# Gated DeltaNet layer: diagonal blocks of X fetched by one transfer from a padded layout, and the inverses stored between X and its blocks

## Chip, cores and metric

The program runs on the 8 cores of one Trainium2 chip. Each core computes one of 8 batch entries, with no exchange between cores. The metric is device time in microseconds of the slowest core.

## What is computed

One layer, for a sequence of 2048 tokens of width 1024 on each core: RMSNorm, one input projection, then two branches, a gated DeltaNet (8 heads of 128) and a gated short convolution (1024 channels), one output projection, the residual and a final RMSNorm. The part that matters here is the DeltaNet in chunks (cut):

```python
A = jnp.where(strict, jnp.einsum('bhnid,bhnjd->bhnij', k_beta, k) * decay, 0.0)
rhs = jnp.concatenate([v_beta, k_beta * jnp.exp(g)[..., None]], axis=-1)
sol = lax.linalg.triangular_solve(eye + A, rhs, left_side=True, lower=True, unit_diagonal=True)
u = sol[..., :DV]
w = sol[..., DV:]
def step(S, inp):
    qd, w_c, u_c, a_c, ks, gl = inp
    v_new = u_c - jnp.einsum('bhck,bhkv->bhcv', w_c, S)
    o = jnp.einsum('bhck,bhkv->bhcv', qd, S) + jnp.einsum('bhij,bhjv->bhiv', a_c, v_new)
    S = S * jnp.exp(gl)[..., None, None] + jnp.einsum('bhck,bhcv->bhkv', ks, v_new)
    return S, o
```

## The kernel before

The kernel has three stages. The first normalises x and turns it into hT. The second is the DeltaNet. The third is the convolution branch (L732) and the output projection (L747).

The DeltaNet stage works through 32 blocks n, each one head and 512 tokens, which are 4 tiles of 128 tokens. The kernel uses tiles of 128 tokens as its chunks. For each tile it builds a 128x128 matrix X (the matrix A above, transposed and scaled) and must invert the unit triangular matrix I + X. It splits X into 8x8 blocks of 16x16. The 8 diagonal blocks of each tile, 32 for a block n, are inverted on GpSimd, one per partition; the rest follows from these inverses by 128x128 products on TensorE.

The way of X and of the inverses goes through DRAM, since data must change partitions:

- VectorE writes Xf (L1030), 128 partitions with 4 tiles of 128 columns.
- SyncE (its queue is called SP) stores Xf into scr_x (L379), waits until it has landed (L383), and loads the 32 diagonal blocks into Xb (L386), which is 32 partitions of 16x16. That is one DMA for each of the 4 tiles.
- GpSimd computes Xoff (L468) and qc (L495), presets UVb (L475), waits for Xb, and solves in 15 steps of two instructions (L480, L483). A copy (L487) writes the transposed inverse and gives the signal uvb_ok.
- SP stores UVb into scr_uv (L389) and loads it into UVc (L395).
- VectorE spreads UVc over the diagonal of UV (L1066, twice), and TensorE multiplies with it (L645).

When a head ends, GpSimd also zeroes the state S (memset L460) for the next head; in its queue this stands behind the first two solve instructions of a later block. TensorE's scan (L690, L695, L700, L706, L707) needs the zeroed state in L695.

All blocks overlap. Every engine's order is fixed when the program is built: each piece of work is a generator that yields a planned time before its instructions, and play() emits the pieces by planned time. T = 20.0 is the planned distance of two blocks, and BACK = 37.5. Each engine then runs its list in order; semaphores alone decide when. So the planned times set only the order. SP's piece for a block is blocks(n); the load of the decay row Grow (L371) is in decay_rows(n). The scratch tensors, Xb and UVb have two buffers each.

Two lines of blocks(n) can't be said in a sentence:

```python
yield T * n + BACK + 1.7
sp.wait_ge(uvb_ok, n + 1)
```

Since n + 1 has its X store at T * n + 36.8 and its block loads at T * n + 38.8, a planned time of T * n + 39.2 stands behind both.

Of the kernel before, what the change touches and what calls it, by code (L numbers as in the profile page):

```python
# [6 lines left out]
F32 = mybir.dt.float32  # L7
# [16 lines left out]
T = 20.0  # L24
# [5 lines left out]
SOLVE, BACK, DECAYED, SPREAD = 21.5, 37.5, 38.2, 46.2  # L30
# [8 lines left out]
def play(*streams):  # L39

    live = []
    for s in streams:
        at = next(s, None)
        if at is not None:
            live.append([at, len(live), s])
    while live:
        first = min(live, key=lambda e: (e[0], e[1]))
        at = next(first[2], None)
        if at is None:
            live.remove(first)  # L50
        else:
            first[0] = at
# [61 lines left out]
def build_nc():  # L114
    nc = bass.Bass("TRN2", target_bir_lowering=False)
# [22 lines left out]
    y_d = nc.dram_tensor("y", [L, D], F32, kind="ExternalOutput").ap()  # L138

    scr_g = nc.dram_tensor("scr_g", [NU, 512], F32, kind="Internal").ap()  # L140
    scr_x = nc.dram_tensor("scr_x", [2, 128, 512], F32, kind="Internal").ap()
    scr_uv = nc.dram_tensor("scr_uv", [2, 32, 512], F32, kind="Internal").ap()

    es = ExitStack()
# [9 lines left out]
    def sbg(name, shape, dt=F32):  # L154
        return esG.enter_context(nc.sbuf_tensor("s_" + name, list(shape), dt))

    def sem(name):
        return es.enter_context(nc.semaphore(name))
# [63 lines left out]
    Xf = sbg("Xf", [128, 4, 128], F32R)  # L222
    Xb = [sbg(f"Xb{i}", [32, 16, 16]) for i in range(2)]
# [37 lines left out]
    g_out, x_out, uv_out, uv_in = (sem(n) for n in ("g_out", "x_out", "uv_out", "uv_in"))  # L261
    xb_in = [sem(f"xb_in{i}") for i in range(2)]
# [30 lines left out]
    def tok(t):  # L293
        return slice(t * 128, (t + 1) * 128)
# [4 lines left out]
    def wait_full(h, key):  # L299

        b, i = BANKS[key]
        h.wait_ge(full[b], i + 1)

    def wait_read(h, key):

        b, i = BANKS[key]
        h.wait_ge(read[b], i + 1)
# [35 lines left out]
    with nc.Block() as block:  # L343

        @block.sync
        def _(sp):
            sp.dma_start(out=ident[:], in_=ident_d).then_inc(id_in, 16)
            for t in range(NXT):
                sp.dma_start(out=xt[t][:], in_=x_d[tok(t), :]).then_inc(x_in[t], 16)
                if t == 0:  # L350
                    sp.dma_start(out=nwb[:], in_=nw_d.partition_broadcast(128)).then_inc(nw_in, 16)
            for out, in_ in ((ltri[:], ltri_d), (mneg[:], mneg_d), (offm[:], offm_d), (diagm[:], diagm_d),
                             (id16[:].rearrange("p a b -> p (a b)"), id16_d), (gnw[:], gnw_d), (cqw[:], cqw_d), (cw[:], cw_d),
                             (cb[:], cb_d), (alog[:], alog_d.partition_broadcast(128)),
                             (dtb[:], dtb_d.partition_broadcast(128))):
                sp.dma_start(out=out, in_=in_).then_inc(c_sp, 16)
            for t in range(NXT, NT):
                sp.wait_ge(hb_ok, t - NXT + 1)
                sp.dma_start(out=xt[t % NXT][:], in_=x_d[tok(t), :]).then_inc(x_in[t % NXT], 16)
            sp.wait_ge(gt_ok, 1)  # L360
            sp.dma_start(out=scr_g.rearrange("n (t k) -> (n t) k", t=4), in_=gT[:]).then_inc(g_out, 16)
            sp.wait_ge(g_out, 16)

            def decay_rows(n):

                if n >= 2:
                    yield T * (n - 2) + WINDOW + 1.0
                    sp.wait_ge(ec_ok, n - 1)
                else:
                    yield T * (n - 3)  # L370
                sp.dma_start(out=Grow[n % 2][:], in_=scr_g[n:n + 1, :].partition_broadcast(128)).then_inc(gr_in[n % 2], 16)  # L371

            def blocks(n):

                s = n % 2
                yield T * n + 16.8
                wait_read(sp, ("G0", n))
                wait_read(sp, ("G1", n))
                sp.dma_start(out=scr_x[s], in_=Xf[:].rearrange("p t n -> p (t n)").bitcast(F32)).then_inc(x_out, 16)  # L379
                yield T * n + 18.8  # L380
                if n >= 2:
                    sp.wait_ge(uvb_ok, n - 1)
                sp.wait_ge(x_out, 16 * (n + 1))  # L383
                for t in range(4):
                    diag = bass.AP(scr_x.tensor, s * 65536 + t * 128, [[16 * 512 + 16, 8], [512, 16], [1, 16]])
                    sp.dma_start(out=Xb[s][t * 8:(t + 1) * 8], in_=diag).then_inc(xb_in[s], 16)  # L386
                yield T * n + BACK + 1.7
                sp.wait_ge(uvb_ok, n + 1)
                sp.dma_start(out=scr_uv[s], in_=UVb[s][:].rearrange("p a u b -> p (a u b)")).then_inc(uv_out, 16)  # L389
                yield T * n + BACK + 4.0  # L390
                sp.wait_ge(uv_out, 16 * (n + 1))
                if n:
                    sp.wait_ge(uv_ok, 2 * n)
                rows = bass.AP(scr_uv.tensor, s * 16384, [[32, 128], [4096, 4], [1, 32]])
                sp.dma_start(out=UVc[:].rearrange("p t u b -> p t (u b)"), in_=rows).then_inc(uv_in, 16)  # L395

            play(*[f(n) for n in range(NU) for f in (decay_rows, blocks)])

            sp.wait_ge(mix_ok, NU)
            sp.dma_start(out=fnwb[:], in_=fnw_d.partition_broadcast(128)).then_inc(fn_in, 16)  # L400
            for t in range(2):
                sp.dma_start(out=xr[t][:], in_=x_d[tok(t), :]).then_inc(xr_in[t], 16)
            for t in range(NT):
                if t + 2 < NT:
                    if t + 2 >= 3:
                        wait_read(sp, ("o0", t - 1))
                        wait_read(sp, ("o1", t - 1))
                    sp.dma_start(out=xr[(t + 2) % 3][:], in_=x_d[tok(t + 2), :]).then_inc(xr_in[(t + 2) % 3], 16)
                sp.wait_ge(y_ok, t + 1)
                sp.dma_start(out=y_d[tok(t), :], in_=yt[t % 3][:]).then_inc(y_out[t % 3], 16)  # L410
            for i in range(3):
                sp.wait_ge(y_out[i], 16 * len(range(i, NT, 3)))

        @block.gpsimd
        def _(pool):
# [46 lines left out]
            def parts(n):  # L462
                yield T * n + 18.0
                wait_read(pool, ("G0", n))
                wait_read(pool, ("G1", n))
                if n >= 2:
                    wait_full(pool, ("QT", n - 2))
                pool.tensor_tensor(out=Xoff[:, n % 2, :, :], in0=Xf[:].bitcast(F32),  # L468
                                   in1=offm[:].unsqueeze(1).to_broadcast([128, 4, 128]), op=ALU.mult).then_inc(xoff_ok, 1)

                yield T * n + SOLVE
                x, u = Xb[n % 2], UVb[n % 2][:, :, 0, :]
                if n >= 2:
                    pool.wait_ge(uv_out, 16 * (n - 1))
                own.up(pool.tensor_copy(out=u, in_=id16[:]))  # L475
                pool.wait_ge(xb_in[n % 2], 64 * (n // 2 + 1))
                for i in range(15, 0, -1):
                    yield T * n + SOLVE + (16 - i)
                    own.wait(pool)
                    own.up(pool.tensor_tensor(out=tw[:, 0:i, i:16], in0=x[:, 0:i, i:i + 1].to_broadcast([32, i, 16 - i]),  # L480
                                              in1=u[:, i:i + 1, i:16].to_broadcast([32, i, 16 - i]), op=ALU.mult))
                    own.wait(pool)
                    own.up(pool.tensor_tensor(out=u[:, 0:i, i:16], in0=u[:, 0:i, i:16], in1=tw[:, 0:i, i:16],  # L483
                                              op=ALU.subtract))
                yield T * n + BACK
                own.wait(pool)
                pool.tensor_copy(out=UVb[n % 2][:, :, 1, :], in_=u.rearrange("p a b -> p b a")).then_inc(uvb_ok, 1)  # L487
# [14 lines left out]
            for s in "kqv":  # L502
                taps(0, s)
                pool.memset(xp[s][:, 0:3].bitcast(F32), 0.0).then_inc(tail_ok, 1)
            play(*[f(n) for n in range(NU) for f in (heads, weights, gram, parts, decayed)])

            pool.wait_ge(mix_ok, NU)
            for q4 in range(4):
                pool.dma_start(out=wo[:, q4 * 4:(q4 + 1) * 4, :],
                               in_=wout_d.rearrange("(g p) n -> p g n", p=128)[:, q4 * 4:(q4 + 1) * 4, :]).then_inc(  # L510
                    wo_in[q4], 16)
            for c in range(8):
# [6 lines left out]
                for tb in range(4):  # L519
                    n = 4 * c + tb  # L520
# [679 lines left out]
```

## Time and profile before

| what | us |
|---|---|
| median of 3 runs | 1116.8 |
| lowest and highest run | 1112.35 and 1119.12 |
| the profiled execution, its time | 1120.38 |
| its span on the slowest core (core 7) | 1118.6 |
| spans of the 8 cores | 1098.7 to 1118.6 |
| DeltaNet stage on core 7, first X store to last | 87.8 to 710.0 |
| TensorE busy on core 7 | 979.6 |
| GpSimd busy on core 7 | 577.9 |

The time of an execution is its slowest core's span and 1.8 us around it. A row of a timeline gives start and duration in us, engine, line and operation, and in brackets the idle time of the engine before it with what ended it. SPq and POOLq are the queues in which SyncE and GpSimd issue transfers; the duration of such a row is the issue, not the transfer.

### The profile page before, as it was taken

Reading aid. Unit: us, or ns where it says so; the run is one execution under the profiler, and the core shown is the slowest. Engines: PE = TensorE matmul, PEld = TensorE weight load, DVE = VectorE, ACT = ScalarE, POOL = GpSimd, SP = SyncE. Lnnn points to the kernel's source line nnn. Section 1 sums busy time; section 2 is a strip of 40 time slices with the busy share of each in tenths; the row PEclk is TensorE's granted clock in tenths of the full one; section 3 lists DMA queues with packets and bytes.
Section 4 is the critical chain, followed back from the end, with each engine's and each line's share of the span. In section 5 each row is a group of like instructions: output and inputs, shape, how many; then the busy total and the mean of one; then the engine's idle time right before and its main releaser. Section 6 shows DMA issues by size and latency. Waiting matters only on the chain.

```text
span 1118.6 us, 22860 instructions; the slowest of 8 cores (1098.7 to 1118.6 us)
## 1 busy us (share of the span) xinstructions
PE 979.6 (88%) x5445; PEld 636.7 (57%) x5445; DVE 560.5 (50%) x1414; ACT 585.0 (52%) x1122; POOL 577.9 (52%) x1437
## 2 busy tenths in 40 slices
PE   1376898999899999989999999889499999999997
PEld 0243676777676776766777676774244444444443
DVE  2543565565655656546566565534144444533333
ACT  4645567667667676767776767643122222222222
POOL 1205776676776776767777776603234444330000
PEclk9999899899999999989999999858799999999999
DMA  8602323212222122222231222106902222203442
GB/s 204 180 23 45 55 45 51 44 45 49 47 47 58 45 52 44 47 47 48 49 56 46 50 45 51 26 6 132 169 1 38 38 41 39 36 1 131 152 153 110
DMA packets 74718, 71.22 MB, mean 64 GB/s; under 512 B 39744, under 2 KB 56928, under 8 KB 74592
## 3 DMA queue, kind: packets, MB, share of 16 engines
q1 hardware_dynamic: 54032, 48.75, 15.7%
q0 software_dynamic: 20560, 21.01, 13.0%
q8 instruction: 52, 0.85, 0.3%
q14 instruction: 74, 0.61, 0.2%
HBM read 71.80 MB, written 18.94 MB: 81 GB/s over the span
## 4 chain that ended last, share of the span: by engine, by line
PE 54%; DMA 13%; DVE 11%; issue 9%; ACT 5%; SPq 4%; POOL 2%; DVEq 1%; ACTq 0%; POOLq 0%
PE p_pb L732 18%; PE p_pb L747 10%; PE p_pb L645 7%; PE p_pb L579 6%; PE p_pb L592 5%; DMA scr_x<-s_Xf 3%; DMA s_wbuf<-wsg 3%; DVE s_td L1054 3%; SPq L386 2%; DVE s_Xf L1010 2%; PE p_pb L605 2%; DMA s_Xb<-scr_x 2%; PE p_pb L617 2%; DMA s_UVc<-scr_uv 2%; DVE s_Xf L1030 1%
## 5 line engine op out<-in xcount | busy, mean ns | idle before, releaser
L732 PE MATMUL p_pb<-s_hT,s_wbuf 128*128 128x512 bf16 x1024 | 226.0, 384 | 14.1 <-DMA s_wbuf<-wsg 14.1
L579 PE MATMUL p_pb<-s_hT,s_wbuf 128*128 128x512 bf16 x768 | 225.6, 391 | 1.5 <-DVE s_AQ L1033 1.5
L480 POOL TENSOR_TENSOR s_tw<-s_Xb,s_UVb 32x15 f32<-32x15 f32 (+7 forms) x480 | 141.2, 294 | 101.6 <-DMA s_Xb<-scr_x 48.6
L483 POOL TENSOR_TENSOR s_UVb<-s_UVb,s_tw 32x15 f32<-32x15 f32 (+7 forms) x480 | 147.2, 307 | 70.0 <-POOL s_tw L480 1.7
L732 PEld LDWEIGHTS p_pb<-s_hT,s_wbuf 128*128 128x128 bf16 x1024 | 101.2, 99 | 138.8 <-issue 21.0
L524 POOL TENSOR_TENSOR s_acc<-s_Bsb,s_acc 128x512 f32<-128x512 f32 x32 | 40.5, 1265 | 130.2 <-DVE s_xp L1130 130.2
L1066 DVE TENSOR_TENSOR s_UV<-s_UVc,s_diagm 128x512 fp32r<-128x512 f32 x64 | 44.1, 730 | 115.0 <-DMA s_UVc<-scr_uv 114.3
L579 PEld LDWEIGHTS p_pb<-s_hT,s_wbuf 128*128 128x128 bf16 x768 | 62.8, 99 | 48.6 <-issue 9.7
L1119 DVE TENSOR_TENSOR s_xp<-p_pb,s_Csb 128x512 f32<-128x512 f32 x32 | 22.1, 692 | 123.7 <-PE p_pb L732 86.9
L1081 DVE TENSOR_TENSOR s_W<-s_W,p_pb 128x512 fp32r<-128x512 f32 x64 | 44.0, 688 | 52.7 <-PE p_pb L645 52.2
L605 PE MATMUL p_pb<-s_hT,s_wbuf 128*128 128x512 bf16 x256 | 70.4, 384 | 0.0
L920 ACT COPY s_Bsb<-p_pb 128x512 f32<-128x512 f32 x32 | 18.8, 586 | 93.0 <-PE p_pb L732 93.0
L896 ACT ACTIVATE s_yv<-p_pb,s_pk 128x128 fp32r<-128x128 f32 x128 | 46.5, 363 | 36.4 <-PE p_pb L695 36.1
L700 PE MATMUL p_pb<-s_yv,s_Ks 128*128 128x128 f32 x128 | 49.6, 388 | 13.1 <-ACT s_yv L896 13.1
L747 PE MATMUL p_pb<-s_wo,s_mixT 128*128 128x512 bf16 x256 | 60.5, 379 | 0.0
L747 PE MATMUL p_pb<-s_wo,s_mixC 128*128 128x512 bf16 x256 | 60.5, 379 | 0.0
L927 ACT ACTIVATE s_junk<-s_rr 128x1024 bf16<-128x1024 f32 x16 | 16.9, 1057 | 79.4 <-DVE s_rr L1139 79.4
L592 PE MATMUL p_pb<-s_xpq,s_dgq 128*128 128x512 f32 x128 | 50.7, 441 | 7.8 <-ACT s_xpq L811 7.8
L541 PE MATMUL p_pb<-s_identb,s_hb 128*128 128x128 bf16 x128 | 16.2, 306 | 47.1 <-DVE s_hb L962 23.8
L878 ACT CAST s_Q<-p_pb 128x512 fp32r<-128x512 f32 x64 | 37.5, 586 | 32.9 <-PE p_pb L645 32.9
L1127 DVE SCALAR_TENSOR_TENSOR s_acc<-s_xp,s_cw,s_acc 128x512 f32<-128x512 f32 x64 | 48.9, 764 | 7.0 <-DVE s_acc L1127 0.5
L995 DVE TENSOR_TENSOR s_Ks<-p_pb,s_ed 128x512 fp32r<-128x512 f32 x32 | 22.1, 692 | 59.1 <-PE p_pb L617 59.1
(160 smaller groups left out, 2291.6 us busy)
## 6 DMA issues: line engine op xcount, KB each, us to landing
s_wbuf<-wsg POOLq DMA_DIRECT2D x64, 256.0 KB, 4.8
s_xt<-x SPq DMA_DIRECT2D x16, 512.0 KB, 9.4
s_Grow<-scr_g SPq DMA_DIRECT2D x32, 256.0 KB, 3.5
scr_x<-s_Xf SPq DMA_DIRECT2D x32, 256.0 KB, 2.0
s_xr<-x SPq DMA_DIRECT2D x16, 512.0 KB, 4.1
y<-s_yt SPq DMA_DIRECT2D x16, 512.0 KB, 2.9
s_wo<-wout POOLq DMA_DIRECT2D x4, 1024.0 KB, 25.8
s_Xb<-scr_x SPq DMA_DIRECT2D x128, 8.0 KB
```

Of the source, the lines that this page charges most:

```text
L480: own.up(pool.tensor_tensor(out=tw[:, 0:i, i:16], in0=x[:, 0:i, i:i + 1].to_broadcast([32, i, 16 - i]), in1=u[:, i:i + 1, i:16].to_broadca ...
L483: own.up(pool.tensor_tensor(out=u[:, 0:i, i:16], in0=u[:, 0:i, i:16], in1=tw[:, 0:i, i:16], op=ALU.subtract))
L579: i = pe.matmul(bank(key)[:, :], lhsT=w[:, c, col[s]:col[s] + 128], rhs=hT[:, c, blk(tb)], start=(c == 0), stop=(c == 7))
L592: i = pe.matmul(bank(key)[:, :], lhsT=dg[s][:, j, :], rhs=xp[s][:, j:j + 512], start=(j == 0), stop=(j == 3))
L605: i = pe.matmul(bank(key)[:, :], lhsT=w[:, c, 384:512], rhs=hT[:, c, blk(tb)], start=(c == 0), stop=(c == 7))
L645: i = pe.matmul(bank((name, n))[:, tok(j)], lhsT=left[:, j, :], rhs=right[:, j, :], start=True, stop=True)
L700: pe.matmul(PB[b][:, 0:128], lhsT=Ks[r][:, j, :], rhs=yv[j % 2][:], start=True, stop=True).then_inc(full[b], 1)
L732: i = pe.matmul(bank(key)[:, :], lhsT=wbuf[n % 2][:, ch, col:col + 128], rhs=hT[:, ch, blk(tb)], start=(ch == 0), stop=(ch == 7))
L747: i = pe.matmul(bank(key)[:, :], lhsT=(mixT if g < 8 else mixC)[:, g % 8, tok(t)], rhs=wo[:, g, half * 512:(half + 1) * 512], start=(g == ...
L896: act.mul(out=yv[j % 2][:], in_=PB[b][:, 0:128], mul=pk[:, 4 * r + j:4 * r + j + 1]).then_inc(read[b], 1)
L1066: dve.tensor_tensor(out=UV[:, u, :, :].rearrange("p t (b n) -> p t b n", b=8), in0=UVc[:, :, u, :].unsqueeze(2).to_broadcast([128, 4, 8, 16]),
L1127: own.up(dve.scalar_tensor_tensor(out=acc3[a][:], in0=xp3[:, j:j + 512], scalar=cw[:, j * 8 + c:j * 8 + c + 1], in1=acc3[a][:], op0=ALU.mu ...
```

## The change

scr_x gets another layout: each tile has 129*128 elements instead of being 128 columns of one 128x512 matrix. A tile's rows are then 128 elements apart, a diagonal block starts 16*128 + 16 = 2064 elements behind the one before, and 8 * 2064 = 129 * 128, so that the first block of the next tile continues the same progression. All 32 diagonal blocks are one access pattern and one DMA. The X store writes runs of 128 elements into 4 tiles. GpSimd waits for 16 on the semaphore of Xb instead of 64. And the planned times of the inverses' store and load fall from BACK + 1.7 and BACK + 4.0 to BACK + 0.6 and BACK + 2.0.

```diff
-    scr_x = nc.dram_tensor("scr_x", [2, 128, 512], F32, kind="Internal").ap()
+    scr_x = nc.dram_tensor("scr_x", [2, 4, 129 * 128], F32, kind="Internal").ap()
...
-                sp.dma_start(out=scr_x[s], in_=Xf[:].rearrange("p t n -> p (t n)").bitcast(F32)).then_inc(x_out, 16)
+
+                rows = bass.AP(scr_x.tensor, s * 66048, [[128, 128], [16512, 4], [1, 128]])
+                sp.dma_start(out=rows, in_=Xf[:].bitcast(F32)).then_inc(x_out, 16)
                 yield T * n + 18.8
                 if n >= 2:
                     sp.wait_ge(uvb_ok, n - 1)
                 sp.wait_ge(x_out, 16 * (n + 1))
-                for t in range(4):
-                    diag = bass.AP(scr_x.tensor, s * 65536 + t * 128, [[16 * 512 + 16, 8], [512, 16], [1, 16]])
-                    sp.dma_start(out=Xb[s][t * 8:(t + 1) * 8], in_=diag).then_inc(xb_in[s], 16)
-                yield T * n + BACK + 1.7
+                diag = bass.AP(scr_x.tensor, s * 66048, [[16 * 128 + 16, 32], [128, 16], [1, 16]])
+                sp.dma_start(out=Xb[s][:], in_=diag).then_inc(xb_in[s], 16)
+                yield T * n + BACK + 0.6
                 sp.wait_ge(uvb_ok, n + 1)
                 sp.dma_start(out=scr_uv[s], in_=UVb[s][:].rearrange("p a u b -> p (a u b)")).then_inc(uv_out, 16)
-                yield T * n + BACK + 4.0
+                yield T * n + BACK + 2.0
...
-                pool.wait_ge(xb_in[n % 2], 64 * (n // 2 + 1))
+                pool.wait_ge(xb_in[n % 2], 16 * (n // 2 + 1))
```

On the SP queue, this is the stretch of one block in the DeltaNet stage before the change. s_Xf and scr_x are X, s_Xb its diagonal blocks, s_UVb the inverses on GpSimd, s_UVc the inverses by rows, s_Grow a decay row.

```order
L371 DMA s_Grow<-scr_g 128x512 [waits ec_ok]
L379 DMA scr_x<-s_Xf 128x512 [waits b4_read,b2_read]
L386 DMA s_Xb<-scr_x 8x16x16 [waits uvb_ok,x_out]
L386 DMA s_Xb<-scr_x 8x16x16 x3
L389 DMA scr_uv<-s_UVb 32x512 [waits uvb_ok]
L395 DMA s_UVc<-scr_uv 128x4x32 [waits uv_out,uv_ok]
```

The store and the load of the inverses of the block before stand here behind all four block loads. After the change the same stretch of the SP queue reads:

```order
L371 DMA s_Grow<-scr_g 128x512 [waits ec_ok]
L381 DMA scr_x<-s_Xf 128x4x128 [waits b4_read,b2_read]
L390 DMA scr_uv<-s_UVb 32x512 [waits uvb_ok]
L387 DMA s_Xb<-scr_x 32x16x16 [waits uvb_ok,x_out]
L396 DMA s_UVc<-scr_uv 128x4x32 [waits uv_out,uv_ok]
```

The store of the inverses has moved ahead of the one block load, which now stands behind the wait for them. The order on TensorE, VectorE, ScalarE and GpSimd is the same as before.

## Rows read from the trace of the kernel before

**Rows 1.** Cores: span and mean granted TensorE clock.

```profile
core 5: 1113.0 us, clock 0.961
core 7: 1118.6 us, clock 0.955
```

**Rows 2.** Windows: stretch, us; busy of PE, PEld, DVE, ACT, POOL; clock, DMA share, GB/s.

```profile
400.00:440.00 40.00, 36.84 (x229) 27.94 (x228) 23.88 (x70) 29.30 (x57) 28.82 (x80) 1.00 0.25 50
480.00:485.00 5.00, 4.45 (x17) 4.00 (x18) 2.35 (x5) 2.04 (x5) 3.95 (x11) 0.50 0.42 58
```

**Rows 3.** Waits of TensorE (100 to 740 us) and of GpSimd: total, times, longest.

```profile
PE p_pb L617 <- ACT s_kq L821: 13.0, 22, 0.9
...
PE p_pb L695 <- POOL s_S L460: 9.7, 8, 2.3
PE p_pb L645 <- DVE s_UV L1066: 8.0, 9, 3.0
...
POOL s_tw L480 <- DMA s_Xb<-scr_x: 48.6, 24, 4.0
```

**Rows 4.** Timeline of the SP queue, an ordinary block.

```profile
428.18 0.33 SPq L379 DMA_DIRECT2D scr_x<-s_Xf  x1
430.48 1.76 SPq L386 DMA_DIRECT2D s_Xb<-scr_x  x4
432.35 0.37 SPq L389 DMA_DIRECT2D scr_uv<-s_UVb  x1
434.13 0.39 SPq L395 DMA_DIRECT2D s_UVc<-scr_uv  x1
...
447.93 0.32 SPq L379 DMA_DIRECT2D scr_x<-s_Xf  x1
```

**Rows 5.** Timeline of GpSimd: the same block, and the copy at 470.21.

```profile
427.85 0.62 POOL L487 COPY s_UVb<-s_UVb 32x256 f32<-32x256 f32 x1
...
431.03 0.39 POOL L475 COPY s_UVb<-s_id 32x256 f32<-32x256 f32 x1
433.77 0.21 POOL L480 TENSOR_TENSOR s_tw<-s_Xb,s_UVb 32x15 f32<-32x15 f32 x1 [2.35 <-DMA s_Xb<-scr_x]
...
470.21 0.61 POOL L487 COPY s_UVb<-s_UVb 32x256 f32<-32x256 f32 x1
```

**Rows 6.** SP queue, third and last X store: core 7, then core 5.

```profile
124.36 0.33 SPq L379 DMA_DIRECT2D scr_x<-s_Xf  x1
...
709.95 0.34 SPq L379 DMA_DIRECT2D scr_x<-s_Xf  x1
...
122.03 0.33 SPq L379 DMA_DIRECT2D scr_x<-s_Xf  x1
...
701.77 0.34 SPq L379 DMA_DIRECT2D scr_x<-s_Xf  x1
```

**Rows 7.** Timeline of the SP queue, the longest block.

```profile
468.31 0.33 SPq L379 DMA_DIRECT2D scr_x<-s_Xf  x1
472.09 2.77 SPq L386 DMA_DIRECT2D s_Xb<-scr_x  x4
...
476.77 0.39 SPq L395 DMA_DIRECT2D s_UVc<-scr_uv  x1
```

**Rows 8.** Timeline of TensorE, the first instruction after three waits.

```profile
454.18 0.30 PE L695 MATMUL p_pb<-s_S,s_Wk 128*128 128x128 f32 x1 [0.67 <-POOL s_S L460]
...
480.55 0.66 PE L645 MATMUL p_pb<-s_Xoff,s_UV 128*128 128x128 f32 x2 [3.02 <-DVE s_UV L1066]
...
718.73 0.66 PE L645 MATMUL p_pb<-s_Xoff,s_UV 128*128 128x128 f32 x2 [1.34 <-DVE s_UV L1066]
```

**Rows 9.** DMA issues: count, KB each, median us from issue to landing.

```profile
s_Grow<-scr_g SPq DMA_DIRECT2D x32, 256.0 KB, 3.5
scr_x<-s_Xf SPq DMA_DIRECT2D x32, 256.0 KB, 2.0
...
s_UVc<-scr_uv SPq DMA_DIRECT2D x32, 64.0 KB, 2.0
```

## The prediction

> **What bounds the kernel now.** I read the cores first: the slowest, core 7, spans 1118.6 us, core 5 follows at 1113.0 [rows 1]. Then busy time by stretch: in 40 us in the middle of the DeltaNet stage TensorE is busy 36.84 us at full clock [rows 2], while VectorE, ScalarE and GpSimd have a quarter or more of their time free. So TensorE bounds the stage, and a change on the SP queue can only give back what TensorE waits for. The table of its waits, from 100 to 740 us, is next [rows 3]: 9.7 us in 8 waits for the zeroed state (the memset L460 on GpSimd), 8.0 us in 9 waits for UV (L1066 on VectorE), and 13.0 us in 22 waits for kq, which is ScalarE's own chain. Only the first two hang on the transfers that the change touches.
>
> How they hang on them is seen in the order of the SP queue in an ordinary block [rows 4]. Take the issue of the X store (L379) as zero, at 428.18. The first of the four block loads (L386) is issued at +2.30, when the store has landed; the four take 1.76 us of the queue; the store of the inverses (L389) is issued at +4.17 and their load (L395) at +5.95, and next block's X store comes at 19.75. On GpSimd [rows 5] the copy that ends an inverse starts at 427.85 and takes 0.62, so the inverses are ready at 428.47, +0.29. They lie finished for 3.9 us, because the queue first waits for X and then issues four loads. And GpSimd has all else done at 431.42 and waits 2.35 us for the X blocks until 433.77, +5.59. Over the run it waits so 24 times, 48.6 us in all [rows 3].
>
> Mostly both lags are hidden. Where they are not, it shows in the length of a block. From the third X store at 124.36 to the 32nd at 709.95 lie 29 blocks [rows 6], 585.6 us, or 20.19 each. With 19.7 for an undisturbed one (rows 4: 19.75) 29 take 571.3, so 14.3 us are excess. Core 5 has 579.7, an excess of 8.4 [rows 6]. The worst block shows how it arises [rows 7]: X store at 468.31, landed only near 472.09, four loads in 2.77 us, and the load of the inverses issued at 476.77, +8.46. Yet the inverses were ready at 470.82 [rows 5]. TensorE waits 3.02 us for UV at 480.55 [rows 8], and the clock granted from 480 to 485 is 0.50, the 1.2 GHz level, after that idle time [rows 2]. A wait here thus costs more than its length. A small one costs less: that of 0.67 us for the memset at 454.18 [rows 8] moves TensorE to where it would have waited for ScalarE shortly after.
>
> **The change part by part.** TensorE, VectorE, ScalarE and GpSimd issue the same instructions in the same order; only SP's differs.
>
> Four block loads become one. Three issues go: the last of four begins 1.76 - 0.44 = 1.3 us after the first (an issue is some 0.44), and the load of one issue has all its pieces queued then. How long it takes no row shows. Below it is bounded by the load of the inverses, also 512 pieces, of 128 bytes: 2.0 us [rows 9]; above by what the four take from first issue to GpSimd's start, 433.77 - 430.48 = 3.3. I take 2.1, since number of pieces and direction are those of the 2.0 row. Gain 1.2.
>
> The X store now writes 512 runs of 512 bytes instead of 128 runs of 2 KB. It takes 2.0 now [rows 9]. Below: 2.0 as now (the same 256 KB in more pieces has no reason to be quicker); above: 3.5, the other 256 KB transfer, Grow [rows 9]. I take 2.2, as the load of the inverses shows that 512 pieces land in the same 2.0 as fewer. Loss 0.2. Together X blocks reach GpSimd 1.0 us earlier (range -0.5 to 1.3).
> The Trainium skill, DMA: Bandwidth & Descriptors, section Specifications, says that transfers need pieces of at least 512 bytes to run at line rate. The new runs stand exactly at that limit, so by it the store stays at 2.0 and the gain of this edit is 1.2; no row of this kernel shows 512-byte runs.
>
> The inverses' store goes between X store and block load. It now is issued at the later of X issue + 0.4 and their being ready + 0.1: +0.4 in the ordinary block instead of +4.17. It lands about 1.9 later, the load follows the block load at about +2.9 instead of +5.95: UV comes 3.0 us earlier (rows 4). What the moved store can delay is the block load, which stands behind its wait for the inverses. That wait ends late where GpSimd is late: in the block of 468.31 the inverses are ready at +2.51 [rows 5], and the block load would be issued at +3.0 instead of +2.1 of an ordinary block, landing at +5.1. But GpSimd, after finishing the inverses, first has Xoff, qc, a small copy and the preset of UVb: from 428.47 to 431.42, 2.95 us [rows 5]. The load behind the inverses needs 0.1 + 0.37 + 0.1 + 2.1 = 2.7. It is hidden with 0.3 us to spare in every block; I cost it at nothing. Were the load 3.3, it would be 3.9 - 2.95 = 0.9 late in such blocks. Behind the waiting SP instruction stand the block load, the inverses' load and the next Grow load, the last issued 5 us or more later: no new delay there.
>
> **The sum.** (a) First block: GpSimd's longest wait for X blocks, 4.0 us [rows 3], is at the start, where TensorE has nothing else and waits on. Gain 1.1. (b) The 14.3 us excess on core 7: the waits for UV go all (3.0 us earlier, no wait is over 3.02); of the memset waits, 8 with 9.7 us, each is shortened by 1.0, which takes all of those like the 0.67 one and leaves about 1 us of the longest. With the low clock behind them I take 12.0 of 14.3. (c) At the stage's end TensorE waits 1.34 us for UV at 718.73 [rows 8], with the last solve behind that started by a block load: gain 1.2. Sum 14.3. The profiled execution took 1120.4 us for a span of 1118.6. Core 7 comes to 1104.3, core 5 to 1113.0 - 1.1 - 7.0 - 1.2 = 1103.7; so the time is 1104.3 + 1.8 = 1106.1. The median of the runs shown, 1116.8, is 3.6 below the profiled one. Part of that difference will be fewer stretched blocks, which the change takes anyway, part a shorter start or end, which stays; I carry half of it, 1.8, and 1106.1 - 1.8 is 1104.3, rounded up to 1104.5: a gain of 12.3. Ordinary blocks, 19.7 us, I expect unchanged: what TensorE waits for there is ScalarE.
>
> **The rivals.** *The store eats the load's gain.* If 512-byte runs cost 1 us more, X blocks come no earlier and all memset waits stay; only UV is early. Then the UV part stays, about 9 of 14.3 (the block of 468.31 alone is 24.8 long, 5.1 of it excess, and blocks like it make up the larger half), less a and half of c: 1120.4 - 9.5 is 1110.9; on the median, 1110. For it: four times the pieces. Against: the 2.0 of rows 9.
>
> *Other waits take the place.* A wait taken from TensorE moves the next ones up: kq, 22 times [rows 3]. If the excess is not of these waits but of transfers late by chance (472.09 - 468.31 = 3.8 for a store with a median of 2.0), the blocks stay stretched through something else, and another core becomes the slowest. Then a and c and a few us of b remain: 1116.8 - 4 = 1113, within 1%.
>
> *Slower: the block load caught behind the inverses.* If the one load lands not in 2.1 but above 4, being one long list of 64-byte pieces with the X store's larger list and the inverses ahead of it, GpSimd starts each solve 1.6 us or more later (0.1 + 0.37 + 0.1 + 4.0 - 2.95), and in 8 heads' worth of blocks the memset and the inverses come late by it. Price: 8 x 1.6 on the memsets, partly doubled by the low clock after them, less the 5 us that early UV gives: 1116.8 + 12.8 - 5 + 4 = about 1129. It decides from a landing of 3.3 on, where start and gain cancel. Against it stands the row of 2.0 for as many pieces.
>
> **How the numbers follow.** Forecast 0.66, the eaten gain 0.14, other waits 0.12, slower 0.08. A measurement of this kernel tells about 1% from no change, which is 11.2 us; the forecast, 12.3, lies just past that line. Its own spread is some 5 us (the store's cost, the luck of late transfers, which core is slowest), so I put 0.48 of its 0.66 beyond the line, counting with it the case that ordinary blocks shrink a little too, and 0.18 within. Faster by over 1%: 0.48; within 1%: 0.18 + 0.14 + 0.12 = 0.44; slower: 0.08. Range: down to 1098 (all of the 14.3, 2.5 at start and end together, and 0.07 us off each of 29 ordinary blocks, 18.8 from 1116.8), up to 1114 (just past the second rival's 1113).
>
> **What would show it.** Right: an SP queue with the inverses' store 0.4 us behind the X store and their load near +2.9; GpSimd's first solve step at about +4.6; TensorE's waits for UV gone and those for the memset under 3 us in all; from third to last X store under 575 us; ordinary blocks still 19.7. Wrong: an X store landing in 3 us or more; GpSimd still at +5.6 or later; the excess still over 8 us with both waits gone; or a span set by another place, such as the start, which differs among cores.

## The result and the profile after

The change makes the kernel faster by half a per cent: 1110.12 us median after (12 executions) against 1115.68 before (12), a ratio of 0.9953 with a 95% interval from 0.9934 to 0.9971. A second measurement gave 0.9952 (0.9932 to 0.9971). The forecast was 1104.5, a gain of 12.3 us or 1.1%; the real gain is 5.6 us, under half of it. Ratios, and means over several executions, leave out the slow ones, in which the cores of one die or of both show a lower clock (two of the twelve after, near 1194 us).

The core listing of the profile after (span, mean granted TensorE clock) replaces [rows 1]. Its slowest core is core 1; the profiled execution took 1107.84 us. That is the lowest of the twelve, while the profiled execution before, 1120.38, lies above all twelve of before: the two profiles are 12.5 us apart where the medians are 5.6 apart.

```profile
core 1: 1106.1 us, clock 0.962
...
core 5: 1096.4 us, clock 0.966
...
core 7: 1099.1 us, clock 0.964
```

Core 7, last before with 1118.6, is 19.5 us shorter, yet the kernel gained 5.6. The waits of core 1's TensorE, from 100 to 740 us (total, times, longest), and GpSimd's wait for the X blocks, from the page, answer to [rows 3]:

```profile
PE p_pb L618 <- ACT s_kq L822: 18.1, 28, 0.9
...
PE p_pb L696 <- POOL s_S L461: 6.5, 4, 2.7
...
POOL s_tw L481 <- DMA s_Xb<-scr_x: 28.2, 19, 3.1
```

On this core the waits for UV are 0.9 us in 2 waits; those for the memset are four instead of eight but hold 6.5 us still, and those for ScalarE's kq have grown from 13.0 us in 22 (core 7 before) to 18.1 in 28. The SP queue of an ordinary block, core 1, against [rows 4]:

```profile
420.28 0.36 SPq L381 DMA_DIRECT2D scr_x<-s_Xf  x1
420.82 0.38 SPq L390 DMA_DIRECT2D scr_uv<-s_UVb  x1
422.83 0.31 SPq L387 DMA_DIRECT2D s_Xb<-scr_x  x1
423.29 0.38 SPq L396 DMA_DIRECT2D s_UVc<-scr_uv  x1
...
439.94 0.36 SPq L381 DMA_DIRECT2D scr_x<-s_Xf  x1
```

With the X store as zero, the inverses' store is now issued at +0.54, the one block load at +2.55, the inverses' load at +3.01, and the next X store at +19.66. On GpSimd, against [rows 5], the inverses are finished at 420.74, all else at 423.68, and the first solve step starts at 424.85, +4.57 instead of +5.59:

```profile
420.12 0.62 POOL L488 COPY s_UVb<-s_UVb 32x256 f32<-32x256 f32 x1
...
423.29 0.39 POOL L476 COPY s_UVb<-s_id 32x256 f32<-32x256 f32 x1
424.85 0.21 POOL L481 TENSOR_TENSOR s_tw<-s_Xb,s_UVb 32x15 f32<-32x15 f32 x1 [1.18 <-DMA s_Xb<-scr_x]
```

The DMA issues (count, KB each, median us to landing), against [rows 9]: the X store with runs of 512 bytes lands in 2.3 instead of 2.0, the one block load in 2.0, and the load of the inverses, which now runs beside the block load, in 2.5 instead of 2.0 (2.1 to 2.5 on the eight cores).

```profile
scr_x<-s_Xf SPq DMA_DIRECT2D x32, 256.0 KB, 2.3
...
s_UVc<-scr_uv SPq DMA_DIRECT2D x32, 64.0 KB, 2.5
s_Xb<-scr_x SPq DMA_DIRECT2D x32, 32.0 KB, 2.0
```

So in an ordinary block the two transfers of X do what was forecast, and the inverses come 2.4 us earlier instead of 3.0. What the blocks make of it shows from the third to the 32nd X store of core 1, against [rows 6]: 696.97 - 122.73 = 574.2 us, 2.9 over 29 x 19.7.

```profile
122.73 0.36 SPq L381 DMA_DIRECT2D scr_x<-s_Xf  x1
...
696.97 0.38 SPq L381 DMA_DIRECT2D scr_x<-s_Xf  x1
```

One core of one execution misleads here, so the table has the means of all eight, in us. Waits are TensorE's from 100 to 745 us, those for kq and yv are for ScalarE; the excess is that of the prediction (third to last X store, less 571.3); the tail runs from the last X store to the end.

| kernel | UV | memset | kq | yv | first to third X store | excess | tail | span |
|---|---|---|---|---|---|---|---|---|
| before | 5.6 | 8.1 | 13.7 | 11.6 | 35.5 | 7.8 | 407.6 | 1108.4 |
| after | 0.3 | 5.6 | 19.1 | 13.8 | 34.8 | 3.4 | 407.7 | 1101.8 |
| after, measured again | 0.4 | 5.7 | 19.1 | 13.6 | 34.9 | 4.1 | 407.4 | 1103.8 |
| one load, old order | 2.1 | 4.9 | 17.0 | 13.6 | 34.7 | 3.7 | 408.0 | 1104.8 |
| order alone | 2.1 | 8.2 | 17.3 | 11.0 | 36.2 | 7.6 | 407.9 | 1110.9 |
| padded, four loads | 5.4 | 10.1 | 12.3 | 10.9 | 36.0 | 8.8 | 408.0 | 1109.4 |
| after, memset early | 0.3 | 0.1 | 19.3 | 16.1 | 34.3 | 0.4 | 407.6 | 1099.2 |

(The spans fell by 6.6 here, 1.6 more than the rest of the row makes up: the first X store came at 86.2 before and at 84.7 after, which the change doesn't touch.)

The sum of the four waits is 39.0 us before and 38.8 after, though the excess fell by 4.4. What changed is their kind: few long ones for many short ones. Some of the long ones cost more than their length, as the clock shows. Windows from 130 to 700 us (columns as in [rows 2]), core 0, then core 7, before, and core 7 after:

```profile
130.00:700.00 570.00, 525.11 (x3210) 398.28 (x3266) 345.73 (x1006) 410.65 (x771) 421.85 (x1173) 1.00 0.23 49
...
130.00:700.00 570.00, 526.49 (x3209) 398.76 (x3210) 337.95 (x981) 404.64 (x763) 412.79 (x1165) 0.98 0.24 49
```

```profile
130.00:700.00 570.00, 529.18 (x3282) 400.60 (x3281) 349.75 (x1010) 413.54 (x780) 428.52 (x1188) 1.00 0.25 49
```

Before, core 7 had 0.98 granted, cores 1, 2 and 5 had 0.99; after, all eight have 1.00. After its wait of 3.02 us core 7 stood at the 1.2 GHz level until about 490 (0.50 from 480 to 485, 0.63 from 485 to 490). But a long wait doesn't always bring this. In the second full block (n = 2, counted from 0) core 1 waited 2.98 us for the memset before, until 130.16, and 2.71 after, until 130.22; before, then after:

```profile
130.00:135.00 5.00, 4.84 (x19) 3.85 (x20) 2.31 (x4) 1.57 (x4) 3.97 (x11) 0.66 0.45 71
...
130.00:135.00 5.00, 4.78 (x31) 4.01 (x31) 1.43 (x3) 3.10 (x6) 3.68 (x11) 1.00 0.33 69
```

In the same block core 0 before had 0.66 from 122 to 127, with a wait of 2.01 until 122.55, and core 6 after 1.00 from 129 to 140, behind a wait of 2.99 until 129.16. So how much of the 4.4 us is the low clock is not shown.

### The profile page after: what moved, and what is told of

Its sections match the earlier page's. It is cut to its first block, busy times and chain, and to the rows that moved or that the text cites. A ratio compares the mean times of both kernels' runs of the same rounds, so it can differ in the third digit from the quotient of the medians.

```text
span 1106.1 us, 22764 instructions; the slowest of 8 cores (1096.4 to 1106.1 us)
## 1 busy us (share of the span) xinstructions
PE 973.9 (88%) x5445; PEld 630.9 (57%) x5445; DVE 561.2 (51%) x1414; ACT 584.7 (53%) x1122; POOL 584.1 (53%) x1437
## 4 chain that ended last, share of the span: by engine, by line
PE 61%; issue 10%; DVE 9%; DMA 8%; ACT 6%; POOL 3%; SPq 2%; DVEq 0%; ACTq 0%; POOLq 0%
PE p_pb L733 18%; PE p_pb L748 10%; PE p_pb L646 9%; PE p_pb L580 8%; PE p_pb L593 5%; DMA s_wbuf<-wsg 3%; PE p_pb L606 3%; DVE s_td L1055 3%; DVE s_Xf L1011 2%; PE p_pb L618 2%; ACT s_kq L822 1%; DMA scr_x<-s_Xf 1%; SPq L356 1%; DMA s_Xb<-scr_x 1%; PE p_pb L701 1%
## 5 line engine op out<-in xcount | busy, mean ns | idle before, releaser
L481 POOL TENSOR_TENSOR s_tw<-s_Xb,s_UVb 32x15 f32<-32x15 f32 (+7 forms) x480 | 144.5, 301 | 81.9 <-DMA s_Xb<-scr_x 28.2
L484 POOL TENSOR_TENSOR s_UVb<-s_UVb,s_tw 32x15 f32<-32x15 f32 (+7 forms) x480 | 149.5, 311 | 70.0 <-POOL s_tw L481 1.7
L1067 DVE TENSOR_TENSOR s_UV<-s_UVc,s_diagm 128x512 fp32r<-128x512 f32 x64 | 43.5, 720 | 66.4 <-DMA s_UVc<-scr_uv 65.9
L701 PE MATMUL p_pb<-s_yv,s_Ks 128*128 128x128 f32 x128 | 49.2, 384 | 13.7 <-ACT s_yv L897 13.6
L1094 DVE SCALAR_TENSOR_TENSOR s_S<-s_S,s_egl,p_pb 128x128 fp32r<-128x128 f32 x128 | 43.5, 340 | 31.3 <-PE p_pb L701 31.3
```

The source lines that it names most:

```text
L701: pe.matmul(PB[b][:, 0:128], lhsT=Ks[r][:, j, :], rhs=yv[j % 2][:], start=True, stop=True).then_inc(full[b], 1)
```

## The experiments

Theory A, with which I went in: the two halves of the change (one load; the order) each give a part, and add up. The rival B: the inverses' place gives nothing, because UV is not what decides. The first runs took the halves alone, the change again, and the memset, the wait that was left, moved ahead of the wait for the X blocks.

**One load, old order.** The change with its two old due times:

```
-                yield T * n + BACK + 0.6
+                yield T * n + BACK + 1.7
...
-                yield T * n + BACK + 2.0
+                yield T * n + BACK + 4.0
```

> The change without its reordering: padded layout and one block load, the inverses' store and load planned where they stood before. Theory A (the gain is of both waits of TensorE, each with its own half of the change): X blocks come 1.0 us earlier, at about +4.5 after the X store, so memset waits shrink from 10 to about 5 us in all, UV waits shrink only by what the shorter issue of loads gives (inverses' store at about +2.8 instead of +4.1), which is 1.3 us and enough for most of them; ratio to before 0.996 to 0.998. Rival B (the whole gain is of the early inverses): ratio 0.999 to 1.001. Rival C (the 512-byte store costs): X store lands 0.3 us later; if that is all that counts, ratio 1.001 or more.

Measured: 0.9944 (0.9920 to 0.9967), 1112.73 us, more than any of the three theories gave this half: all of the gain is in it. UV waits are down from 5.6 to 2.1 us here too: the inverses' store stands behind one issue instead of four.

**Order alone.** The kernel before, with `BACK + 0.6` and `BACK + 2.0`:

> The change without its layout: four block loads as before, only the inverses' store planned between X store and block loads, their load behind these. Theory A: UV waits gone (under 1 us in all), memset waits as before (8 to 10 us) or a little more, since the first solve steps now run beside the spread of UV on VectorE; ratio 0.996 to 0.999. Rival B: ratio as of the full change, 0.995. Rival C (the early UV spread collides with GpSimd): memset later by 0.5 us, ratio 1.000 or more.

Measured: 0.9991 (0.9975 to 1.0006), 1117.55 us: no difference. UV waits fell to 2.1 us, not under 1, and kq waits rose from 13.7 to 17.3. The second full block, in which TensorE waits for the memset on every core, got worse, 22.76 us on the mean of the cores against 20.67. Its SP queue and its first solve step, core 0 (as in [rows 4] and [rows 5]):

```profile
125.48 0.33 SPq L379 DMA_DIRECT2D scr_x<-s_Xf  x1
128.01 0.33 SPq L389 DMA_DIRECT2D scr_uv<-s_UVb  x1
128.50 1.67 SPq L386 DMA_DIRECT2D s_Xb<-scr_x  x4
...
131.62 0.21 POOL L480 TENSOR_TENSOR s_tw<-s_Xb,s_UVb 32x15 f32<-32x15 f32 x1 [0.77 <-DMA s_Xb<-scr_x]
```

The inverses are ready late in this block, their store went out only at +2.53, and the block loads behind it at +3.02. On the mean of the cores the loads begin at +2.77 instead of +2.11, the first solve step at +6.03 instead of +5.42, and the memset at +7.70 instead of +6.71. With four loads, the mechanism of my slower rival is there, in one block.

**The change once more.**

> The change itself, once more, to set the others beside it on one chip: ratio 0.993 to 0.997. Theory A asks for about the sum of the two halves; its profile should again show memset waits of about 5 us in 4 blocks on every core, and UV waits under 1 us. A theory that the first profile was a lucky draw asks for a core with a block over 22 us again.

Measured: 0.9952 (0.9932 to 0.9971), 1113.1 us, against 0.9944 for one load in the old order: the order adds nothing to one load that these intervals could show.

**The memset ahead of the X wait, on the change.** In GpSimd's part of the state:

```
-                    yield T * n + SCAN - 0.9
+                    yield T * n + SCAN - 3.0
```

> The change plus one edit: the memset of the state is planned at SCAN - 3.0 instead of SCAN - 0.9, so that on GpSimd it stands ahead of the preset of UVb and of the wait for X blocks. Theory A (what is left of the excess hangs on the memset behind late X blocks, 5 us per core): memset waits gone, ratio 0.990 to 0.993, 3 to 5 us below the change. Rival (other waits take the place, ScalarE's kq): memset waits gone, kq waits longer, the time as that of the change within 1 us.

Measured: 0.9898 (0.9875 to 0.9921), 1107.81 us, the first version a per cent below before. The waits for the memset are gone on every core. The next runs tried it on the kernel before, on one load in the old order, and again on the change.

> The kernel before with the memset of the state alone moved ahead of the wait for X blocks (planned at SCAN - 3.0). Theory A2 (long waits of TensorE cost time, by the low clock behind them; of them the memset's are worth as much as all that the change takes): memset waits from 8 us to 0, UV waits about 5 us as before, ratio 0.993 to 0.996, that is about the gain of the change. Rival (ScalarE's waits take the place): ratio 0.998 to 1.001.

Measured: 0.9972 (0.9953 to 0.9992), outside both expectations. With no wait for the memset, UV still makes 6.3 us of waits.

> One block load and the early memset, with the inverses' transfers where they stood before: the combination of the two edits without the reordering. If the reordering is worth nothing (its half alone gave 0.9991), this equals the change with early memset, 0.990, within 0.0015. If the early inverses matter once the memset is out of the way, it is 1 to 3 us slower, 0.991 to 0.993, with UV waits of 2 us or more on some cores.

Measured: 0.9932 (0.9909 to 0.9955), 1107.28 us.

> The change with the early memset, a second time, to set it beside the run above on one chip: 0.988 to 0.992, memset waits 0, ScalarE's waits (kq and yv) 35 us per core.

Measured: 0.9914 (0.9895 to 0.9933), 1106.79 us. The last two are 0.0018 apart, a little more than the 0.0015 that was allowed for "equal", and their intervals overlap. So no run shows that the new order is needed, and an advantage of a microsecond or two isn't excluded. Core 5, the waits left in the kernel of 0.9914:

```profile
PE p_pb L618 <- ACT s_kq L822: 18.8, 27, 0.9
...
PE p_pb L646 <- DVE s_UV L1067: 1.3, 2, 0.7
```

**The layout alone.** Padded, but four loads of 8 partitions, in the old order:

```
+                for t in range(4):
+                    diag = bass.AP(scr_x.tensor, s * 66048 + t * 16512, [[16 * 128 + 16, 8], [128, 16], [1, 16]])
+                    sp.dma_start(out=Xb[s][t * 8:(t + 1) * 8], in_=diag).then_inc(xb_in[s], 16)
```

> The padded layout alone: X store in 512-byte runs, four block loads as before, the old order. This measures the store's cost by itself: landing 2.3 instead of 2.0, X blocks 0.3 us later than before. Theory A2: memset waits 1 to 2 us more in all, ratio 1.000 to 1.003. A theory that the layout itself makes the gathers quicker (128-element row pitch) asks for X blocks no later than before and a ratio under 0.998.

Measured: 1.0035 (1.0021 to 1.0049), 1119.73 us, slower, and just above the 1.003 expected at most. The X store lands in 2.3, and in one block, n = 26, the block loads begin at +3.84 instead of +2.40 on the mean of the cores; that block is 22.8 us long instead of 20.7.

**The change with the old order in the second full block.** In one execution of the change that block is 21.25 us long on the mean of the cores, with one load in the old order 20.16. Here `BACK + (1.7 if n == 1 else 0.6)` and `BACK + (4.0 if n == 1 else 2.0)`.

> The change, with the inverses of block 1 alone left in their old place (behind the block load of block 2); read for block 2 only, mean over 8 cores. Theory (in block 2 the reordering costs: UV's spread on VectorE comes beside GpSimd's first solve steps and stretches them, and the memset stands behind them): the memset at about +6.2 instead of +6.9 after the X store, block 2 about 20.2 us long instead of 21.3, as in the kernel with one block load and the old order. Rival (block 2 is long from the start of the stage, whatever the order): memset and length as in the change.

Measured in one execution: 1108.21 us beside 1112.36; the block is 19.79 long. What the early inverses do there is seen in the change, core 0: GpSimd, then VectorE.

```profile
121.57 0.23 POOL L484 TENSOR_TENSOR s_UVb<-s_UVb,s_tw 32x15 f32<-32x15 f32 x1
121.94 0.74 POOL L481 TENSOR_TENSOR s_tw<-s_Xb,s_UVb 32x28 f32<-32x28 f32 x1
122.82 0.52 POOL L484 TENSOR_TENSOR s_UVb<-s_UVb,s_tw 32x28 f32<-32x28 f32 x1
123.28 0.19 POOL L461 MEMSET s_S<- 128x128 f32 x1
...
121.90 1.33 DVE L1067 TENSOR_TENSOR s_UV<-s_UVc,s_diagm 128x512 fp32r<-128x512 f32 x2 [2.86 <-DMA s_UVc<-scr_uv]
```

And with the old order in this block, core 2, the same steps; VectorE's spread of UV starts only after them, at 130.95:

```profile
128.86 0.23 POOL L481 TENSOR_TENSOR s_tw<-s_Xb,s_UVb 32x28 f32<-32x28 f32 x1
129.23 0.25 POOL L484 TENSOR_TENSOR s_UVb<-s_UVb,s_tw 32x28 f32<-32x28 f32 x1
129.43 0.20 POOL L461 MEMSET s_S<- 128x128 f32 x1
...
130.95 1.30 DVE L1067 TENSOR_TENSOR s_UV<-s_UVc,s_diagm 128x512 fp32r<-128x512 f32 x2 [5.67 <-DMA s_UVc<-scr_uv]
```

Two steps take 0.74 and 0.52 us beside the spread and 0.23 and 0.25 without it, and the memset is queued right behind them. The memset falls 6.11 us after the X store instead of 6.87 on the mean, and TensorE's wait for it is 1.67 instead of 2.42. The stretched steps are only half of this: from first step to memset it is 1.29 us here and 1.68 in the change. The other half is a later first step, +4.82 here and +5.19 in the change, whose block load was issued at +2.91 instead of +2.41. The inverses were ready at +1.56 there, so the load waited for the X store to land, with the inverses' store in flight beside it.

**Which cores gain.** The times of the cores, over the executions that count in the ratios, show what no single profile does (mean span, us; even cores 0, 2, 4, 6; odd cores 1, 3, 5, 7):

| kernel (executions) | even | odd | slowest |
|---|---|---|---|
| before, beside the later runs (21, 21, 12) | 1105.1, 1102.7, 1102.2 | 1110.5, 1108.4, 1110.2 | 1116.3, 1113.7, 1114.2 |
| order alone (10) | 1104.4 | 1112.7 | 1115.8 |
| padded, four loads (11, 6) | 1105.2, 1106.6 | 1114.7, 1118.0 | 1117.8, 1120.6 |
| before, memset early (9) | 1101.7 | 1104.3 | 1110.4 |
| one load, old order (6) | 1104.4 | 1104.1 | 1110.4 |
| the change (10, 10) | 1104.1, 1104.6 | 1102.2, 1105.6 | 1108.5, 1110.9 |

With four loads the odd cores are 5 to 11 us longer (in 48 of the 54 executions of before; in the single one beside the 1108.21 they were 3.8 shorter), with one they are within 2. With four loads and the early memset the gap is 2.6, so most of it goes by the wait for the memset. A difference that fits is in the queue's own issue times. The tile's listing (duration in ns: least, median, most) of before, core 0, then core 1:

```profile
L386 SPq DMA_DIRECT2D s_Xb<-scr_x x128: 281/318/655, 83.4 to 697.5; - x128
...
L386 SPq DMA_DIRECT2D s_Xb<-scr_x x128: 281/442/1449, 88.4 to 709.2; - x128
```

All even cores have 318, all odd ones 442: four take 1.38 us of the queue there and 1.76 here. GpSimd waits 28.9 to 33.0 us for X blocks on even cores and 37.1 to 44.6 on odd ones, and TensorE for the memset 4.3 to 8.6 against 9.3 to 10.9. The last runs tested this with two loads, next to four again. Two loads:

```
+                for t in range(2):
+                    diag = bass.AP(scr_x.tensor, s * 66048 + t * 33024, [[16 * 128 + 16, 16], [128, 16], [1, 16]])
+                    sp.dma_start(out=Xb[s][t * 16:(t + 1) * 16], in_=diag).then_inc(xb_in[s], 16)
```

> Padded layout, two loads of 16 partitions instead of one of 32 or four of 8, inverses in the old place. In the runs so far the mean span of the odd cores (1, 3, 5, 7) is about 5 us above that of the even cores with four loads (some 1110.5 against 1105.2), 10 us with four loads from the padded layout, and nothing with one load. In the profile of before an even core spends 1.38 us on the queue for four loads, an odd one 1.76 (0.32 against 0.44 each). Theory D (issue time: each further small load holds the queue 0.32 us on an even and 0.44 on an odd core, so the last load begins later there, and every block that is on the edge pays for it): with two loads the last begins 0.3 to 0.45 after the first, two cores' kinds differ in that by 0.13 instead of 0.37; memset waits of odd cores 6 to 8 us and no more than 1.5 above the even ones; odd spans 1 to 4 us above even; ratio 0.994 to 0.999. Rival (several small loads in the queue at all are what the odd cores suffer from, through landings, not issue): odd cores stay 8 us or more above even ones, memset waits there 10 us or more, ratio 1.000 to 1.004.

Measured: 1.0002 (0.9980 to 1.0025), just above Theory D's range. What it said of the gap holds: even 1106.5, odd 1107.9, a gap of 1.4 us. Both kinds of cores now issue alike (core 0, then core 1), and the waits for the memset are 5.1 to 8.6 on odd and 4.9 to 7.8 on even cores:

```profile
L388 SPq DMA_DIRECT2D s_Xb<-scr_x x64: 312/384/585, 88.0 to 703.2; - x64
...
L388 SPq DMA_DIRECT2D s_Xb<-scr_x x64: 312/382/525, 85.0 to 694.6; - x64
```

> The padded layout with four loads of 8 partitions once more, beside the two loads on the same chip. If odd cores pay for the longer issue (Theory D) and it is no matter of the one chip: odd spans 7 to 12 us above even, four loads take 1.75 us of the queue on odd and 1.38 on even cores, ratio 1.002 to 1.005. Rival (the gap was that chip's): odd and even within 3 us, ratio 0.999 to 1.002.

Measured: 1.0062 (1.0031 to 1.0093), 1123.11 us, odd cores 11.4 us above even ones: the gap comes with four loads on each of three chips. Its ratio is above the expected 1.005. Odd core 7 and even core 2, waits for the memset:

```profile
PE p_pb L696 <- POOL s_S L461: 13.0, 8, 2.9
```

```profile
PE p_pb L696 <- POOL s_S L461: 9.5, 8, 2.4
```

## Why the prediction was wrong in size

The time, 1110.1, lies in the range, and in an ordinary block the transfers moved as said; the step that failed is term (b) of the sum, "12.0 of 14.3", which measured 4.4.

**Term (b).** It took the excess of core 7 in one execution for what the change gives back. But 14.3 was the highest of the eight, and 11.2 of it lay in three blocks of 22.7, 22.8 and 24.8 us. The mean was 7.8, and it fell to 3.4 (4.1 when measured again), so the term is 4.4 or 3.7 on the mean core. With 0.7 from the start and nothing from the tail that makes 5.0, near the measured 5.6. Core 7 did come down to an excess of 2.1, but then another core was last: in both kernels the cores also differ by their start and tail (first X store 81 to 89 us, tail 404 to 411), and the slowest of eight sits 5 to 6 us above their mean (1108.5 against 1103.2 after). The execution was an unlucky one too, at 1120.38 above all twelve of before, whose median is 1115.68; the prediction carried 1.8 us for that, half of the distance to the three runs that it had. What the change removes as a rule, beside before on one chip, is 4.9 us on the odd cores and 0.5 on the even ones, and 5.4 on the slowest.

**The memset waits.** Part of the same term: "leaves about 1 us of the longest". X blocks came 1.0 us earlier, as said, in ordinary blocks, but four of the eight waits stayed, 5.6 us on the mean, where the prediction had under 3. In three of those blocks the landings are late: on the mean of the cores the first solve step starts at +5.82, +6.19 and +5.25 instead of the ordinary +4.57. Core 1 after, the second of the three (n = 26), SP queue, then TensorE:

```profile
597.49 0.36 SPq L381 DMA_DIRECT2D scr_x<-s_Xf  x1
597.96 0.45 SPq L390 DMA_DIRECT2D scr_uv<-s_UVb  x1
601.13 0.31 SPq L387 DMA_DIRECT2D s_Xb<-scr_x  x1
...
604.99 0.30 PE L696 MATMUL p_pb<-s_S,s_Wk 128*128 128x128 f32 x1 [1.85 <-POOL s_S L461]
```

The block load is issued at +3.64 instead of +2.55; on the mean of the cores it is +3.87 here, and was +2.40 before. In the fourth, the second full block, the early inverses delay the block load and the early UV stretches GpSimd's steps, as shown. What the moved store can delay the prediction costed "at nothing", as hidden "in every block". The early memset takes all four, worth the further 0.4 to 0.5%.

**The order half.** "UV waits go all" is right, 5.6 to 0.3, but they were worth nothing: with one load in the old order they are 2.1, and the order alone turned them into waits for kq at an unchanged time. I had named this as a rival, at 0.12, and it describes this half. The first rival's figure, 1110, is what was measured, but by luck: its condition, a store dearer by 1 us, was not met (0.3), and its 9.5 does not come out of the terms that it names. Nor does the low end of "-0.5 to 1.3" for the X blocks: the bounds given (load 3.3, store 3.5) make -1.5.

**The single durations** held: the X store 2.3 (I took 2.2), the block load 2.0 (2.1), the first solve step +4.57 (+4.6), inverses' load issued at +3.01 (+2.9), ordinary blocks 19.66 (19.7). Term (a) gave 0.7 of 1.1. Term (c), 1.2, gave nothing: the wait for UV at the stage's end, 0.8 to 1.3 us on all cores before, is gone on all, yet the tail is 407.6 before and 407.7 after.

By the rule of the Trainium skill cited ahead (DMA: Bandwidth & Descriptors, section Specifications: at least 512 bytes for line rate), as the prediction read it, the store would have stayed at 2.0. The traces have 2.3 in every padded kernel, and the measurement decides.

**What stays open.** Why the block load of n = 26 comes only at +3.8 to +4.0 in every kernel with the padded layout, on the mean of the cores, and at +2.4 to +2.6 in those without; and why an odd core takes 442 ns to issue a load of 8 partitions, an even one 318. For the second, the runs show that the gap in time comes and goes with this issue time, not what makes it, and no run changed the issue time alone. Two loads also left the even cores at 1106.5 against 1102.2 before. A store 0.3 us slower is not enough to explain it, since with the same store and one load they were at 1104.4 against 1105.1.

## What to carry to other kernels

A gain read off the slowest core of one execution is an upper end, since that core is last by everything that happened to be long in it: work out the excess of every core, take the mean for what a change gives back, and see where that execution stands among the others. A wait that is taken away is worth what the following wait doesn't take back, so ask for each half of a change what is late next, and try it alone. And before a transfer is made faster for an instruction that waits for it, look whether what TensorE needs can be done ahead of that wait: here one due time, moved by 2.1 us, gave about as much again as the whole change.

## What the runs showed of the hardware

- Odd and even cores issue the same small load differently: 442 against 318 ns (medians) for 8 partitions, in every kernel with four loads; with 16 partitions both take 382 to 390 in the median, with all 32 they take 313 to 326.
- GpSimd's steps stretch beside a VectorE instruction with two inputs from SBUF: 0.23 to 0.74 us and 0.25 to 0.52. The Trainium skill, GPSIMD Engine Reference, section Specifications, says that GpSimd shares its SBUF interfaces with VectorE, with contention when a VectorE instruction has two SBUF inputs; the spread at L1067 is one, and the trace agrees, with 0.74 and 0.52 us for the two steps beside it.
- The same 256 KB to DRAM in runs of 512 bytes land in 2.3 us, in runs of 2 KB in 2.0, and the layout that brings the shorter runs cost, with nothing else changed, 0.35 and 0.62% in two measurements.
